# Normalizer of the RG-LRU layer computed in a pass of its own, with one square root per channel tile and direction

## The chip, the cores and the metric

The kernel runs on the 8 cores of one Trainium2 chip, one batch element to a core, with no exchange between cores. The metric is the device time of one execution, in microseconds (us), of the slowest core. The names of the engines in the rows are PE (TensorE, matrix multiply), PEld (its weight loads), DVE (VectorE), ACT (ScalarE, the activation functions), POOL (GpSimd) and SP (SyncE, which here only issues transfers).

## The reference, cut to what matters

Two layers work on 2048 latent tokens and 256 context tokens. Layer 0 is a gated linear recurrence with state expansion and is not touched. Layer 1 is a Griffin RG-LRU in both directions, `d` = 0 (forward) and 1 (backward):

```python
def coeffs(xb, d):
    r  = sigmoid(einsum(xh, w_a[d]) + b_a[d])
    ig = sigmoid(einsum(xh, w_x[d]) + b_x[d])
    log_a = -RG_C * r * softplus(-lam[d])
    a = exp(log_a)
    u = sqrt(-expm1(2.0 * log_a)) * (ig * xb)
    return a, u
# h[t] = a[t] * h[t-1] + u[t], over 256 context and then 2048 latent tokens, per direction
# y = (h_forward + h_backward) * silu(g), then the output projection
```

`E` is 2048 channels in 8 heads of 256; `w_a` and `w_x` are block diagonal, 256 x 256 for each head.

## The kernel before

Channels lie on the 128 partitions and tokens along the free dimension. All tiles that matter are slices of one SBUF tensor, `arena`, which is why the rows name only `arena`. `pb` stands for the eight PSUM banks, handed out in turn by `newbank`.

A small scheduler (`Prog`) records every operation with the keys it reads and writes, in the order in which the Python code emits them. Each engine's queue is that order. Before an instruction it puts a semaphore wait for each operation that it depends on, unless an earlier wait of the same engine already covers it. Dependences on the engine's own earlier operations count as well (except on PE), so an instruction that reads what its own engine has just written, or overwrites what it has just read, also waits on a semaphore. Nothing reorders the queues.

Layer 1 runs over 8 heads (`hh`). The head prologue goes over two channel tiles of 128 (`a`): projection matmuls (line 770), evacuation by ACT (774, 777, 778), gate product on DVE (779), the convolution on DVE (784 and 787, three taps) and a cast to bf16 on POOL (790). Then come four groups, one for each channel tile (`ao`) and direction `d`, each over five token blocks: one of 256 tokens and four of 512. `order` is 0, 1, 2, 3, 4 forward and 0, 4, 3, 2, 1 backward. In a block:

- PE computes two banks of coefficients (812), emitted one block ahead by `emit_coef`;
- ACT computes `tr_` = tanh (821) and `tig` = tanh (822) from the banks, then from `tr_` the tiles `tth` = tanh (825), `ta` = exp (826, the decay a) and `ta2` = exp (827);
- DVE computes `ts_` = (`ta2` + 1) * `tth` (828), ACT takes its square root in place (830), DVE computes `tu` from `tig` and the convolved input (831), and POOL multiplies `tu` by `ts_` (834);
- DVE scans (839 forward, 849 backward). Backward, POOL copies the carry (852) and adds forward and backward states into `tsum` (856), and DVE multiplies by the gate and writes the permuted result to `O1` (862).

Every one of the tiles `tr_`, `tig`, `ta`, `ta2`, `tth`, `ts_`, `tu`, `thb`, `tsum` is a single buffer. The square root needs another activation table than tanh and exp, so an ACT_TABLE_LOAD, which the program's source does not show, stands ahead of each square root and ahead of the next tanh. The coefficient weights `axb` of a head have two buffers, loaded by a transfer on POOL's queue (757) at the head's start.

Of the kernel before, what the change touches and what calls it, by code (L numbers as in the profile page):

```python
# [180 lines left out]
def build_nc(dbg=False, stop_after=None):  # L181
# [20 lines left out]
    with contextlib.ExitStack() as st:  # L202
# [521 lines left out]
        if stop_after is None:  # L724
# [25 lines left out]
            for hh in range(8):  # L750
                wb = rgwb[0]
                wk = "rgwb0"
                ab = axb[hh % 2]
# [40 lines left out]
                for ao in range(2):  # L794
                    ct = 2 * hh + ao
                    for d in (0, 1):
# [8 lines left out]
                        def emit_coef(bi, ao=ao, d=d, ab=ab, ak=ak):  # L805
                            s0, sz = LB[bi]
                            ba, ka = newbank()
                            bx, kx = newbank()
                            for (bk, bkey, axi) in ((ba, ka, 0), (bx, kx, 1)):
# [5 lines left out]
                            return (ba, ka, bx, kx)  # L815

                        nxt = emit_coef(order[0])
                        for step, bi in enumerate(order):
                            s0, sz = LB[bi]
                            ba, ka, bx, kx = nxt  # L820
                            P.act(lambda e, ba=ba, sz=sz, hb_a=hb_a: e.activation(out=tr_[:, 0:sz], in_=ba[:, 0:sz], func=AF.Tanh, bias=hb_a, scale=0.5), r=ka + ["rgvh"], w=["tr"])  # L821
                            P.act(lambda e, bx=bx, sz=sz, hb_x=hb_x: e.activation(out=tig[:, 0:sz], in_=bx[:, 0:sz], func=AF.Tanh, bias=hb_x, scale=0.5), r=kx + ["rgvh"], w=["tig"])
                            if step + 1 < len(order):
                                nxt = emit_coef(order[step + 1])
                            P.act(lambda e, sz=sz, chh=chh: e.activation(out=tth[:, 0:sz], in_=tr_[:, 0:sz], func=AF.Tanh, bias=chh, scale=chh), r=["tr", "chhv"], w=["tth"])
                            P.act(lambda e, sz=sz, clq=clq: e.activation(out=ta[:, 0:sz], in_=tr_[:, 0:sz], func=AF.Exp, bias=clq, scale=clq), r=["tr", "clqv"], w=["ta"])
                            P.act(lambda e, sz=sz, cl=cl: e.activation(out=ta2[:, 0:sz], in_=tr_[:, 0:sz], func=AF.Exp, bias=cl, scale=cl), r=["tr", "clv"], w=["ta2"])  # L827
                            P.dve(lambda e, sz=sz: e.scalar_tensor_tensor(out=ts_[:, 0:sz], in0=ta2[:, 0:sz], scalar=1.0, in1=tth[:, 0:sz], op0=ALU.add, op1=ALU.mult),  # L828
                                  r=["ta2", "tth"], w=["ts"])
                            P.act(lambda e, sz=sz: e.activation(out=ts_[:, 0:sz], in_=ts_[:, 0:sz], func=AF.Sqrt), r=["ts"], w=["ts"])  # L830
# [84 lines left out]
```

How the kernel before makes its waits and increments, by code:

```python
                def body(eng):  # L131
                    for i, o in enumerate(ops):
                        if o["eng"] != ename:
                            continue
                        for s, v in waits[i]:
                            eng.wait_ge(sems[s], v)
                        if o["fn"] is None:
                            continue
                        ins = o["fn"](eng)
                        if i in sig:
                            ins.then_inc(sems[sig[i][0]], 16 if o["dma"] else 1)
```

## Time and profile before

| | |
|---|---|
| runs shown | 4561.39 and 4574.63 us, median 4568.01 us |
| profiled execution, its own time | 4562.52 us |
| its span on the slowest core (core 4) | 4561.0 us; the eight cores 4543.1 to 4561.0 us |
| ACT busy | 2088.4 us (46%), 3219 instructions |
| PE busy | 2197.2 us (48%) |
| DVE busy | 1868.2 us (41%), 3050 instructions |
| POOL busy | 1269.5 us (28%), 1986 instructions |
| chain of work that ended last, by engine | ACT 24%, DVE 21%, issue 21%, PE 16%, POOL 11%, DMA 6% |
| group part of layer 1 and head prologues | from about 2760 us to 4386 us of the span |

The page shows one execution on the slowest core. A group row gives line, engine and operation, then what is written and read, the count, the busy time, the mean of one in ns, and the idle time of the engine just before, with what ended it. A timeline row gives the start in us, how long it took, engine, line and operation; in brackets stands how long the engine had been idle and what released it. A releaser is inferred from semaphore events.

### The profile page before, as it was taken

What the parts mean: (1) busy time and instruction counts of PE and PEld (TensorE: products, weight loads), DVE (VectorE), ACT (ScalarE), POOL (GpSimd) and SP (SyncE); (2) the same over time, 40 slices, a digit from 0 to 9 for tenths busy, and PEclk for the clock granted to TensorE, in tenths of its full rate; (3) what the DMA queues carried; (4) which work ended last, traced back from release to release, by engine and by line L of the source; (5) the groups of instructions that cost most, each with busy time, mean ns of one, the idle gap of its engine ahead of it and who ended that gap; (6) DMA issues with size and microseconds to landing.
All of it is one profiled execution on the core that took longest, in us unless ns stands there. A gap on an engine that the chain in (4) does not pass through costs nothing.

```text
span 4561.0 us, 39165 instructions; the slowest of 8 cores (4543.1 to 4561.0 us)
## 1 busy us (share of the span) xinstructions
PE 2197.2 (48%) x10278; PEld 1062.2 (23%) x10432; DVE 1868.2 (41%) x3050; ACT 2088.4 (46%) x3219; POOL 1269.5 (28%) x1986
## 2 busy tenths in 40 slices
PE   4255665555665555665556734234242433424155
PEld 1133332323333333333333211011010101101022
DVE  2344343444344344343442244454453545445333
ACT  1334433344433344433340034766768676676721
POOL 0045433345333355333440001222221222222200
PEclk7567776667766667766677856566565656656578
DMA  4200000000000000000004521000000000000032
GB/s 89 63 12 12 9 4 12 12 12 12 1 12 12 12 12 12 1 12 12 12 1 110 149 74 33 0 14 5 9 14 0 14 0 14 5 9 5 0 83 102
DMA packets 22550, 111.74 MB, mean 24 GB/s; under 512 B 2742, under 2 KB 2870, under 8 KB 17210
## 3 DMA queue, kind: packets, MB, share of 16 engines
q0 software_dynamic: 6912, 54.53, 6.7%
q1 hardware_dynamic: 15420, 54.70, 3.6%
q8 instruction: 88, 1.44, 0.1%
q14 instruction: 130, 1.06, 0.1%
HBM read 145.92 MB, written 17.83 MB: 36 GB/s over the span
## 4 chain that ended last, share of the span: by engine, by line
ACT 24%; DVE 21%; issue 21%; PE 16%; POOL 11%; DMA 6%; DVEq 1%; ACTq 0%; SPq 0%; POOLq 0%
PE pb L529 4%; POOL arena L587 3%; DMA arena<-x 3%; DVE arena L828 2%; POOL arena L834 2%; ACT L821 2%; DVE arena L787 2%; ACT arena L830 2%; ACT L538 2%; DVE arena L849 2%; DVE arena L831 2%; DVE arena L651 2%; PE pb L770 2%; POOL arena L856 2%; POOL arena L585 2%
## 5 line engine op out<-in xcount | busy, mean ns | idle before, releaser
L529 PE MATMUL pb<-arena 128*128 128x512 bf16 (+1 forms) x3136 | 739.1, 401 | 152.4 <-ACT arena L538 131.1
L812 PE MATMUL pb<-arena 128*128 128x512 bf16 (+1 forms) x627 | 250.6, 550 | 836.5 <-ACT arena L821 678.2
L555 POOL TENSOR_SCALAR arena<-arena 128x512 f32<-128x512 f32 (+1 forms) x160 | 219.8, 1389 | 1246.0 <-ACT arena L554 1246.0
L529 PEld LDWEIGHTS pb<-arena 128*128 128x128 bf16 x3200 | 344.2, 109 | 534.7 <-issue 273.8
L834 POOL TENSOR_TENSOR arena<-arena 128x512 f32<-128x512 f32 (+1 forms) x160 | 184.6, 1154 | 879.1 <-ACT arena L830 878.6
L770 PE MATMUL pb<-arena 128*128 128x512 bf16 (+1 forms) x1129 | 296.8, 427 | 172.6 <-ACT arena L821 128.3
L830 ACT ACT_TABLE_LOAD x160 | 205.3, 1283 | 277.6 <-DVE arena L828 276.7
L700 ACT ACTIVATE arena<-pb 128x512 bf16<-128x512 f32 (+1 forms) x80 | 44.3, 554 | 608.1 <-PE pb L698 608.1
L601 PE MATMUL pb<-ident,arena 128*128 128x128 bf16 x864 | 101.4, 246 | 418.8 <-POOL arena L587 376.4
L812 PEld LDWEIGHTS pb<-arena 128*128 128x128 bf16 x640 | 65.1, 118 | 1018.6 <-issue 1012.2
L443 PE MATMUL pb<-arena 128*128 128x512 bf16 x1066 | 245.6, 390 | 112.3 <-DMA arena<-rgwo 70.7
L552 DVE TENSOR_SCALAR arena<-arena,small 128x512 f32<-128x512 f32 (+1 forms) x160 | 78.2, 519 | 530.1 <-ACT arena L544 529.8
L583 ACT ACTIVATE arena<-arena 128x512 f32<-128x512 f32 (+1 forms) x160 | 93.9, 587 | 345.6 <-DVE arena L579 243.3
L692 PE MATMUL pb<-arena 128*128 128x128 bf16 x288 | 82.7, 287 | 285.7 <-DVE arena L685 285.7
L770 PEld LDWEIGHTS pb<-arena 128*128 128x128 bf16 x1152 | 124.4, 111 | 347.7 <-issue 260.8
L828 DVE SCALAR_TENSOR_TENSOR arena<-arena 128x512 f32<-128x512 f32 (+1 forms) x160 | 113.8, 711 | 219.3 <-ACT arena L827 219.3
L821 ACT ACT_TABLE_LOAD x152 | 195.0, 1283 | 12.5 <-PE pb L812 10.0
L862 DVE SCALAR_TENSOR_TENSOR arena<-arena 128x512 bf16<-128x512 f32 x64 | 156.4, 2444 | 105.7 <-POOL arena L856 105.7
L649 POOL TENSOR_SCALAR arena<-arena,small 128x128 bf16<-128x128 f32 x544 | 189.3, 365 | 0.1
L651 DVE SCALAR_TENSOR_TENSOR arena<-arena,small,pb 128x128 f32<-128x128 f32 x544 | 177.3, 347 | 19.8 <-ACT small L624 8.6
L587 POOL TENSOR_TENSOR arena<-arena 128x512 bf16<-128x512 f32 (+1 forms) x160 | 184.9, 1156 | 0.3 <-issue 0.3
L585 POOL TENSOR_TENSOR arena<-arena 128x512 bf16<-128x512 f32 (+1 forms) x160 | 184.6, 1154 | 0.3 <-issue 0.3
(153 smaller groups left out, 4804.3 us busy)
## 6 DMA issues: line engine op xcount, KB each, us to landing
arena<-x SPq DMA_DIRECT2D x64, 512.0 KB, 4.0
arena<-hgw POOLq DMA_DIRECT2D x16, 1280.0 KB, 9.8
arena<-adaw POOLq DMA_DIRECT2D x12, 1024.0 KB, 9.8
x<-arena SPq DMA_DIRECT2D x16, 512.0 KB, 2.9
arena<-rgw POOLq DMA_DIRECT2D x8, 1024.0 KB, 8.1
out<-arena SPq DMA_DIRECT2D x16, 512.0 KB, 2.9
arena<-hgwo POOLq DMA_DIRECT2D x2, 2048.0 KB, 22.8
arena<-rgax POOLq DMA_DIRECT2D x8, 512.0 KB, 5.3
```

The costliest lines, as they stand in the source:

```text
L443: P.pe(lambda e, bk=bk, ec=ec, half=half, col0=col0: e.matmul(bk[:, :], lhsT=Oall[:, ec, col0:col0 + 128], rhs=wo[:, ec, half * 512:(half ...
L529: P.pe(lambda e, bk=bk, wb=wb, kc=kc, jj=jj, s0=s0, sz=sz: e.matmul(bk[:, 0:sz], lhsT=wb[:, kc, jj * 128:(jj + 1) * 128], rhs=hT[:, kc, s0 ...
L555: P.pool(lambda e, sg=sg, sz=sz: e.tensor_scalar(out=sg[:, 0:sz], in0=sg[:, 0:sz], scalar1=-1.0, scalar2=1.0, op0=ALU.mult, op1=ALU.add), ...
L585: P.pool(lambda e, e1=e1, d=d, s0=s0, sz=sz: e.tensor_tensor(out=Qd[d][:, s0:s0 + sz], in0=q32[:, 0:sz], in1=e1[:, 0:sz], op=ALU.mult), r= ...
L587: P.pool(lambda e, e2=e2, sg=sg, d=d, s0=s0, sz=sz: e.tensor_tensor(out=Kd[d][:, s0:s0 + sz], in0=sg[:, 0:sz], in1=e2[:, 0:sz], op=ALU.mul ...
L651: P.dve(lambda e, bk=bk, sl=sl, tcur=tcur, tprev=tprev, rcol=rcol: e.scalar_tensor_tensor(out=tcur, in0=tprev, scalar=rcol, in1=bk[:, sl * ...
L770: P.pe(lambda e, bk=bk, wb=wb, a=a, kc=kc, co=co, s0=s0, sz=sz: e.matmul(bk[:, 0:sz], lhsT=wb[:, a, kc, co:co + 128], rhs=hT1[:, kc, s0:s0 ...
L812: P.pe(lambda e, bk=bk, ab=ab, q=q, ao=ao, ic=ic, s0=s0, sz=sz: e.matmul(bk[:, 0:sz], lhsT=ab[:, q, ao * 128:(ao + 1) * 128], rhs=xcb[:, i ...
L821: P.act(lambda e, ba=ba, sz=sz, hb_a=hb_a: e.activation(out=tr_[:, 0:sz], in_=ba[:, 0:sz], func=AF.Tanh, bias=hb_a, scale=0.5), r=ka + ["r ...
L828: P.dve(lambda e, sz=sz: e.scalar_tensor_tensor(out=ts_[:, 0:sz], in0=ta2[:, 0:sz], scalar=1.0, in1=tth[:, 0:sz], op0=ALU.add, op1=ALU.mul ...
L830: P.act(lambda e, sz=sz: e.activation(out=ts_[:, 0:sz], in_=ts_[:, 0:sz], func=AF.Sqrt), r=["ts"], w=["ts"])
L834: P.pool(lambda e, sz=sz: e.tensor_tensor(out=tu[:, 0:sz], in0=tu[:, 0:sz], in1=ts_[:, 0:sz], op=ALU.mult), r=["tu", "ts"], w=["tu"])
```

## The change

The normalizer's square root leaves the block loop. Each group now has two passes. Pass 1 goes over the five blocks in the order 0 to 4: PE computes the `w_a` bank alone, ACT computes `tr_`, `tth` and `ta2`, and DVE writes the radicand into a new tile `s2all` of 2304 columns. Then ACT takes one square root over all 2304 columns in place. Pass 2 goes over the blocks in scan order, computes the `w_a` bank and `tr_` again, and `tig`, `ta`, `tu` as before; POOL multiplies by a slice of `s2all`. To make room, `ts_` and `tsum` go (the sum of the two directions is now written in place into `thb`), and `axb` has one buffer, whose load for the next head is issued at the end of the head.

```diff
-            axb = [A.bf16(8 * 256).rearrange("p (q n) -> p q n", n=256) for _ in range(2)]
+            axb = [A.bf16(8 * 256).rearrange("p (q n) -> p q n", n=256)]
-            ts_ = A.f32(512); tu = A.f32(512); thb = A.f32(512); tsum = A.f32(512)
+            tu = A.f32(512); thb = A.f32(512)
+            s2all = A.f32(NT)
...
-                ab = axb[hh % 2]
+                ab = axb[0]
-                P.dma(lambda e, ab=ab, hh=hh: e.dma_start(out=ab, in_=rgax_d[hh]), w=[ak], q="pool")
+                if hh == 0:
+                    P.dma(lambda e, ab=ab, hh=hh: e.dma_start(out=ab, in_=rgax_d[hh]), w=[ak], q="pool")
...
+                        nxt = emit_coef(0, False)
+                        for bi in range(5):
+                            s0, sz = LB[bi]
+                            (ba, ka), = nxt
+                            P.act(... activation(out=tr_[:, 0:sz], in_=ba[:, 0:sz], func=AF.Tanh, bias=hb_a, scale=0.5), r=ka + ["rgvh"], w=["tr"])
+                            if bi + 1 < 5:
+                                nxt = emit_coef(bi + 1, False)
+                            P.act(... activation(out=tth[:, 0:sz], in_=tr_[:, 0:sz], func=AF.Tanh, bias=chh, scale=chh), r=["tr", "chhv"], w=["tth"])
+                            P.act(... activation(out=ta2[:, 0:sz], in_=tr_[:, 0:sz], func=AF.Exp, bias=cl, scale=cl), r=["tr", "clv"], w=["ta2"])
+                            P.dve(... scalar_tensor_tensor(out=s2all[:, s0:s0 + sz], in0=ta2[:, 0:sz], scalar=1.0, in1=tth[:, 0:sz], op0=ALU.add, op1=ALU.mult),
+                                  r=["ta2", "tth"], w=["s2_%d" % bi])
+                        s2k = ["s2_%d" % b_ for b_ in range(5)]
+                        P.act(lambda e: e.activation(out=s2all[:, :], in_=s2all[:, :], func=AF.Sqrt), r=s2k, w=s2k)
+                        nxt = emit_coef(order[0], True)
                         for step, bi in enumerate(order):
...
-                            P.act(... out=tth ... Tanh ...)
-                            P.act(... out=ta2 ... Exp ...)
-                            P.dve(... out=ts_ ...)
-                            P.act(... activation(out=ts_[:, 0:sz], in_=ts_[:, 0:sz], func=AF.Sqrt), r=["ts"], w=["ts"])
...
-                            P.pool(... in0=tu[:, 0:sz], in1=ts_[:, 0:sz], op=ALU.mult), r=["tu", "ts"], w=["tu"])
+                            P.pool(... in0=tu[:, 0:sz], in1=s2all[:, s0:s0 + sz], op=ALU.mult), r=["tu", "s2_%d" % bi], w=["tu"])
...
-                                    P.pool(... out=tsum[:, 0:sz], in0=thb[:, 0:sz], in1=hf[:, l0:l0 + sz], op=ALU.add),
-                                           r=["thb", "hf%d" % bi], w=["tsum"])
+                                    P.pool(... out=thb[:, 0:sz], in0=thb[:, 0:sz], in1=hf[:, l0:l0 + sz], op=ALU.add),
+                                           r=["thb", "carry", "hf%d" % bi], w=["thb"])
...
+                if hh + 1 < 8:
+                    P.dma(lambda e, ab=ab, hh=hh: e.dma_start(out=ab, in_=rgax_d[hh + 1]), w=[ak], q="pool")
```

ACT's queue in the middle of a group, with the waits of each instruction (`s_pe`, `s_act`, `s_dve`, `s_pool` are the engines' semaphores; table loads are not in these listings). Before, a block of 512 tokens and the start of the next:

```order
L821 ACTIVATE arena<-pb,rgvh 128x512 [waits s_pe]
L822 ACTIVATE arena<-pb,rgvh 128x512 [waits s_pe,s_dve]
L825 ACTIVATE arena<-arena,small 128x512 [waits s_act]
L826 ACTIVATE arena<-arena,small 128x512 [waits s_dve]
L827 ACTIVATE arena<-arena,small 128x512
L830 ACTIVATE arena<-arena 128x512 [waits s_dve]
L821 ACTIVATE arena<-pb,rgvh 128x512 [waits s_pe]
```

Now, the end of pass 1 (two blocks, lines 825, 828, 829), the square root (833) and the start of pass 2 (838, 839, 842):

```order
L825 ACTIVATE arena<-pb,rgvh 128x512 [waits s_pe,s_act]
L828 ACTIVATE arena<-arena,small 128x512 [waits s_dve,s_act]
L829 ACTIVATE arena<-arena,small 128x512
L825 ACTIVATE arena<-pb,rgvh 128x512 [waits s_pe,s_act]
L828 ACTIVATE arena<-arena,small 128x512 [waits s_dve,s_act]
L829 ACTIVATE arena<-arena,small 128x512
L833 ACTIVATE arena<-arena 128x2304 [waits s_dve]
L838 ACTIVATE arena<-pb,rgvh 128x256 [waits s_pe]
L839 ACTIVATE arena<-pb,rgvh 128x256 [waits s_pe]
L842 ACTIVATE arena<-arena,small 128x256 [waits s_act]
L838 ACTIVATE arena<-pb,rgvh 128x512 [waits s_pe,s_act]
L839 ACTIVATE arena<-pb,rgvh 128x512 [waits s_pe,s_dve]
```

The square root and the load ahead of it stood in every block; now they stand once, behind the fifth radicand, and all of pass 2 is queued behind them. In pass 1 the first tanh has a new wait on ACT itself, and the second waits for DVE's radicand of the block before.

DVE's queue from the first block of a backward group (the two scans are 849 before and 861 now, the write to `O1` 862 and 874). Before:

```order
L828 SCALAR_TENSOR_TENSOR arena<-arena 128x256 [waits s_act]
L831 SCALAR_TENSOR_TENSOR arena<-arena 128x256
L849 SCALAR_TENSOR_TENSOR arena<-arena 128x256 [waits s_pool]
L828 SCALAR_TENSOR_TENSOR arena<-arena 128x512 [waits s_act]
L831 SCALAR_TENSOR_TENSOR arena<-arena 128x512
L849 SCALAR_TENSOR_TENSOR arena<-arena,small 128x512 [waits s_pool]
L862 SCALAR_TENSOR_TENSOR arena<-arena 128x16x32 [waits s_pool]
```

Now (830 is the radicand, 843 is `tu`):

```order
L830 SCALAR_TENSOR_TENSOR arena<-arena 128x256 [waits s_act]
L830 SCALAR_TENSOR_TENSOR arena<-arena 128x512 [waits s_act] x4
L843 SCALAR_TENSOR_TENSOR arena<-arena 128x256 [waits s_act]
L861 SCALAR_TENSOR_TENSOR arena<-arena 128x256 [waits s_act,s_pool]
L843 SCALAR_TENSOR_TENSOR arena<-arena 128x512 [waits s_dve,s_act]
L861 SCALAR_TENSOR_TENSOR arena<-arena,small 128x512 [waits s_pool,s_act]
L874 SCALAR_TENSOR_TENSOR arena<-arena 128x16x32 [waits s_pool]
```

All five radicands have moved ahead of the first scan of their group and stand directly behind the last DVE operation of the group before. The `tu` operation of a block has a wait on DVE's own scan of the block before.

POOL's queue in a backward group, the multiplication of a block, the carry copy and the sum. Before:

```order
L834 TENSOR_TENSOR arena<-arena 128x512 [waits s_act,s_dve]
L852 COPY small<-arena 128x1 [waits s_dve]
L856 TENSOR_TENSOR arena<-arena 128x512
L834 TENSOR_TENSOR arena<-arena 128x512 [waits s_act,s_dve]
L852 COPY small<-arena 128x1 [waits s_dve]
```

Now:

```order
L846 TENSOR_TENSOR arena<-arena 128x512 [waits s_dve]
L864 COPY small<-arena 128x1 [waits s_dve]
L868 TENSOR_TENSOR arena<-arena 128x512 [waits s_pool]
L846 TENSOR_TENSOR arena<-arena 128x512 [waits s_dve]
L864 COPY small<-arena 128x1 [waits s_dve]
```

The order is the same. The multiplication no longer waits for ACT, and the sum has a new wait for POOL's own carry copy, because it overwrites the tile that the copy reads.

## Rows read from the trace of the kernel before

**Rows 1.** Groups of instructions by form, layer 1: costs of the pieces
```profile
L812 PE MATMUL pb<-arena 128*128 128x512 bf16 x499 | 220.4, 597 | 654.0 <-ACT arena L821 582.1 <-POOL arena L790 56.8 <-ACT arena L830 8.4
L830 ACT ACT_TABLE_LOAD x160 | 205.3, 1283 | 277.6 <-DVE arena L828 276.7 <-DVE arena L831 0.9
L821 ACT ACT_TABLE_LOAD x152 | 195.0, 1283 | 12.5 <-PE pb L812 10.0
...
L821 ACT ACTIVATE arena<-pb,rgvh 128x512 f32<-128x512 f32 x128 | 87.9, 687 | 1.5
...
L834 POOL TENSOR_TENSOR arena<-arena 128x256 f32<-128x256 f32 x32 | 23.2, 725 | 120.5 <-ACT arena L830 120.0 <-DVE arena L831 0.4
...
L821 ACT ACTIVATE arena<-pb,rgvh 128x256 f32<-128x256 f32 x32 | 15.1, 473 | 43.3 <-PE pb L812 43.0
...
L830 ACT ACTIVATE arena<-arena 128x256 f32<-128x256 f32 x32 | 13.3, 416 | 0.4
...
L849 DVE TENSOR_TENSOR_SCAN arena<-arena 128x256 f32<-128x256 f32 x16 | 11.1, 691 | 40.0 <-POOL arena L834 40.0
```

**Rows 2.** Timeline of a forward block of 512 tokens: start, duration, engine, line
```profile
2830.37 0.81 ACT L825 ACTIVATE arena<-arena,small 128x512 f32<-128x512 f32 x1
...
2831.78 0.81 ACT L827 ACTIVATE arena<-arena,small 128x512 f32<-128x512 f32 x1
2832.69 0.69 DVE L828 SCALAR_TENSOR_TENSOR arena<-arena 128x512 f32<-128x512 f32 x1 [1.93 <-ACT arena L827]
...
2833.46 1.28 ACT L830 ACT_TABLE_LOAD   x1 [0.87 <-DVE arena L828]
2834.75 0.63 ACT L830 ACTIVATE arena<-arena 128x512 f32<-128x512 f32 x1
...
2835.59 1.26 POOL L834 TENSOR_TENSOR arena<-arena 128x512 f32<-128x512 f32 x1 [6.22 <-ACT arena L830]
2836.70 0.69 ACT L821 ACTIVATE arena<-pb,rgvh 128x512 f32<-128x512 f32 x1
2836.95 1.28 DVE L839 TENSOR_TENSOR_SCAN arena<-arena 128x512 f32<-128x512 f32 x1 [2.97 <-POOL arena L834]
```

**Rows 3.** Timeline of a backward block of 512 tokens, to the next sum's use
```profile
2865.72 1.28 DVE L849 TENSOR_TENSOR_SCAN arena<-arena,small 128x512 f32<-128x512 f32 x1 [2.97 <-POOL arena L834]
...
2867.14 0.18 POOL L852 COPY small<-arena 128x1 f32<-128x1 f32 x1 [1.52 <-DVE arena L849]
2867.28 1.26 POOL L856 TENSOR_TENSOR arena<-arena 128x512 f32<-128x512 f32 x1
...
2868.65 2.44 DVE L862 SCALAR_TENSOR_TENSOR arena<-arena 128x512 bf16<-128x512 f32 x1 [1.64 <-POOL arena L856]
2870.70 0.90 DVE L828 SCALAR_TENSOR_TENSOR arena<-arena 128x512 f32<-128x512 f32 x1
...
2878.08 2.44 DVE L862 SCALAR_TENSOR_TENSOR arena<-arena 128x512 bf16<-128x512 f32 x1 [1.64 <-POOL arena L856]
```

**Rows 4.** Timeline, two dependent ACT instructions in a row (norm of layer 1)
```profile
2731.23 0.20 ACT L373 ACTIVATE small<-small 128x1 f32<-128x1 f32 x1
2731.52 0.20 ACT L374 ACTIVATE small<-small 128x1 f32<-128x1 f32 x1
```

**Rows 5.** Timeline, first and last instructions of the groups of the first head
```profile
2820.44 1.28 ACT L821 ACT_TABLE_LOAD   x1 [1.21 <-PE pb L812]
...
2851.90 1.28 DVE L839 TENSOR_TENSOR_SCAN arena<-arena 128x512 f32<-128x512 f32 x1 [2.97 <-POOL arena L834]
...
2896.96 2.44 DVE L862 SCALAR_TENSOR_TENSOR arena<-arena 128x512 bf16<-128x512 f32 x1 [1.64 <-POOL arena L856]
2899.02 0.63 DVE L828 SCALAR_TENSOR_TENSOR arena<-arena 128x256 f32<-128x256 f32 x1
...
2933.26 1.28 DVE L839 TENSOR_TENSOR_SCAN arena<-arena 128x512 f32<-128x512 f32 x1 [2.97 <-POOL arena L834]
```

**Rows 6.** DMA issues by line: KB each, us from issue to landing
```profile
arena<-rgax POOLq DMA_DIRECT2D x8, 512.0 KB, 5.3
```

More of the change, by code:

```diff
@@ L803, in build_nc, with emit_coef @@
                         chh = chhv[:, ct, d:d + 1]
-                        def emit_coef(bi, ao=ao, d=d, ab=ab, ak=ak):
+                        def emit_coef(bi, both, ao=ao, d=d, ab=ab, ak=ak):
                             s0, sz = LB[bi]
-                            ba, ka = newbank()
-                            bx, kx = newbank()
-                            for (bk, bkey, axi) in ((ba, ka, 0), (bx, kx, 1)):
+                            res = []
+                            for axi in ((0, 1) if both else (0,)):
+                                bk, bkey = newbank()
                                 for ic in range(2):
@@ L814, in emit_coef @@
                                         start=(ic == 0), stop=(ic == 1)), r=[ak] + xcbk(bi), w=bkey)
-                            return (ba, ka, bx, kx)
-                        nxt = emit_coef(order[0])
+                                res.append((bk, bkey))
+                            return res
+                        nxt = emit_coef(0, False)
+                        for bi in range(5):
+                            s0, sz = LB[bi]
+                            (ba, ka), = nxt
+                            P.act(lambda e, ba=ba, sz=sz, hb_a=hb_a: e.activation(out=tr_[:, 0:sz], in_=ba[:, 0:sz], func=AF.Tanh, bias=hb_a, scale=0.5), r=ka + ["rgvh"], w=["tr"])
+                            if bi + 1 < 5:
+                                nxt = emit_coef(bi + 1, False)
+                            P.act(lambda e, sz=sz, chh=chh: e.activation(out=tth[:, 0:sz], in_=tr_[:, 0:sz], func=AF.Tanh, bias=chh, scale=chh), r=["tr", "chhv"], w=["tth"])
+                            P.act(lambda e, sz=sz, cl=cl: e.activation(out=ta2[:, 0:sz], in_=tr_[:, 0:sz], func=AF.Exp, bias=cl, scale=cl), r=["tr", "clv"], w=["ta2"])
+                            P.dve(lambda e, sz=sz, s0=s0: e.scalar_tensor_tensor(out=s2all[:, s0:s0 + sz], in0=ta2[:, 0:sz], scalar=1.0, in1=tth[:, 0:sz], op0=ALU.add, op1=ALU.mult),
+                                  r=["ta2", "tth"], w=["s2_%d" % bi])
+                        s2k = ["s2_%d" % b_ for b_ in range(5)]
+                        P.act(lambda e: e.activation(out=s2all[:, :], in_=s2all[:, :], func=AF.Sqrt), r=s2k, w=s2k)
+                        nxt = emit_coef(order[0], True)
                         for step, bi in enumerate(order):
                             s0, sz = LB[bi]
-                            ba, ka, bx, kx = nxt
+                            (ba, ka), (bx, kx) = nxt
                             P.act(lambda e, ba=ba, sz=sz, hb_a=hb_a: e.activation(out=tr_[:, 0:sz], in_=ba[:, 0:sz], func=AF.Tanh, bias=hb_a, scale=0.5), r=ka + ["rgvh"], w=["tr"])
@@ L823, in build_nc @@
                             if step + 1 < len(order):
-                                nxt = emit_coef(order[step + 1])
-                            P.act(lambda e, sz=sz, chh=chh: e.activation(out=tth[:, 0:sz], in_=tr_[:, 0:sz], func=AF.Tanh, bias=chh, scale=chh), r=["tr", "chhv"], w=["tth"])
+                                nxt = emit_coef(order[step + 1], True)
                             P.act(lambda e, sz=sz, clq=clq: e.activation(out=ta[:, 0:sz], in_=tr_[:, 0:sz], func=AF.Exp, bias=clq, scale=clq), r=["tr", "clqv"], w=["ta"])
[L827 to L830, printed above, removed]
                             P.dve(lambda e, sz=sz, ao=ao, s0=s0: e.scalar_tensor_tensor(out=tu[:, 0:sz], in0=tig[:, 0:sz], scalar=1.0, in1=xc[:, ao, s0:s0 + sz],
```

11 lines of the change are left out of this document (6 added, 5 removed).

## The prediction

> **What bounds the kernel now.** I read the groups by form first, then the timeline of two blocks of layer 1. Everything ahead of the groups of layer 1 and everything behind them is untouched, so only the 32 groups (8 heads, two channel tiles, two directions) count. The first thing to see is the price of changing the activation table: 160 loads ahead of the square root and 152 ahead of the next tanh, 1.283 us each, some 400 us together [rows 1]. The reader is tempted to subtract most of that. The timeline says what it is really part of.
>
> Forward, a block is one ring through all engines. ACT starts `tth` at 2830.37, `ta2` at 2831.78 (so successive activations start 0.705 us apart and overlap by 0.105), DVE forms the radicand 0.10 us after `ta2` ends, ACT gets it 0.08 us after DVE ends, loads the table (1.28), takes the root (0.63) and is back at the next block's `tr_` at 2836.70 [rows 2]. That is 6.33 us, and with `tr_` and `tig` in front (0.687 - 0.105 = 0.58 each [rows 1]) 7.49 us for a block. POOL's multiplication (1.26) and the scan (1.28) hang off the side of this ring and don't lengthen it. So forward ACT with its loads sets the pace.
>
> Backward, the write to `O1` starts at 2868.65 and again at 2878.08, 9.43 us apart [rows 3]. Here the ring runs through DVE and POOL as well: `O1` start to radicand end 2.05 + 0.90, hand-over 0.08, load 1.29, root 0.63, then 0.21 to POOL, 1.26, 0.10, scan 1.28, 0.14 to the carry copy, 0.14 to the sum, 1.26, 0.11: together 9.45, as measured [rows 2, 3]. It goes round because DVE's queue is in order: the next radicand stands behind the write to `O1`, which waits for the scan and the sum.
>
> **What is removed and added.** Two table changes for a group instead of ten: 64 loads in place of the 312 of the rows, 248 x 1.283 = 318 us of ACT. The roots go from 128 x 0.63 + 13.3 = 94 us to 32 long ones. From 256 to 512 columns a root grows from 0.416 to 0.63 us, 0.214 for 256 columns [rows 1, 2], so 2304 columns take 0.63 + 7 x 0.214 = 2.13 us, 68 us in all. `tr_` is computed twice: +87.9 + 15.1 = 103 us [rows 1]. ACT is busy about 241 us less. But it is also split into two passes that can't overlap: pass 2 waits for the root, the root for the fifth radicand, and all of pass 1's radicands but the first stand, in effect, behind the last DVE work of the previous group. What used to run beside the scans now runs ahead of them.
>
> *Pass 1, one block of 512.* Through DVE: `tth` to `ta2` 0.705, `ta2` 0.81, 0.10, radicand 0.69, 0.08 back to the next `tth` (it overwrites what the radicand reads): 2.38 us. Through ACT alone: the next `tr_` now waits until `ta2` has ended; two dependent activations stand 0.09 us apart instead of overlapping (2731.43 to 2731.52 [rows 4]): 0.705 + 0.81 + 0.09 + 0.69 + 0.09 = 2.38 us. The two agree, so I take 2.38. If the waits cost nothing at all it is 0.58 + 0.705 + 0.705 = 1.99. From the second block's `tth` to the fifth radicand's end: 2.30 + 3 x 2.38 = 9.44 us.
>
> *Root and first block of pass 2.* 0.08 + 1.29 (load) + 2.13 + 1.32 (load, as from 2835.38 to 2836.70 [rows 2]) + `tr_` 0.37 + `tig` 0.47 + 0.10 + `tu` about 0.40 (less than the 0.69 of 512 columns, scaled a little above the scan's ratio) + 0.14 + POOL 0.725 + 0.10 + scan 0.69 [rows 1 to 3] = 7.82 us. Together with pass 1: 17.26 us, during which no other scan runs.
>
> *Pass 2, forward.* ACT has three activations for a block and is early; the ring is now DVE and POOL, because `tu` is one buffer and the scan must have read it: 0.09 + 0.69 + 0.14 + 1.26 + 0.10 + 1.28 = 3.56 us, four times 14.24.
>
> *Pass 2, backward.* From `O1` start: 2.95 to the end of the DVE operation behind it (now `tu`), 0.14 + 1.26 + 0.10 + 1.28 for product and scan, 0.14 + 0.18 + 0.09 + 1.26 + 0.11 for copy, sum and hand-over. The sum is written in place, so it waits for the copy to end; I take ACT's gap of 0.09 for POOL's, which makes 0.13 more than the 0.14 from copy to sum now [rows 3]. 7.51 us a block. The first 512 block takes 3.56 and then 1.78 to its `O1`: 5.34 + 3 x 7.51 = 27.87 us.
>
> **The four groups of a head** [rows 5], each against its own stretch of before:
> - first forward group: from the first 512-column bank (2820.44) 0.78 + 17.26 + 14.24 = 32.28, before 2853.18 - 2820.44 = 32.74: -0.46. It gains least because its first block used to hide behind POOL's cast.
> - backward: from the last forward scan 0.48 + 17.26 + 27.87 = 45.61, before 2896.96 - 2853.18 = 43.78: +1.83, twice.
> - second forward group: from the start of the last `O1` write, 2.06 + 0.63 + 0.08 + 17.26 + 14.24 = 34.27, before 2934.54 - 2896.96 = 37.58: -3.31.
>
> Sum for a head -0.46 + 1.83 - 3.31 + 1.83 = -0.11 us, for eight -1 us. Costed at nothing: the added `w_a` matmuls (PE works up to eight banks ahead; price below if not), and the single `axb` buffer: its load is issued at the same place behind the last sum, lands in 5.3 us [rows 6], and the next head's projections and convolutions lie between. Uncovered it would be 7 x 5.3 = 37 us. The head prologue keeps its length, since it hangs on DVE behind the last `O1` write.
>
> **Rule against rows.** The rows price a table change at one load of 1.28 us plus 0.01 to 0.04 of gaps [rows 2]. The Trainium skill, "ScalarE: Activation LUTs", section "What ACT_TABLE_LOAD costs", puts a switch at about 2.66 us, the load and a drain of 1.38 us. No such drain is seen ahead of the load in this trace, the 0.87 us of idle time there is the radicand and its hand-over. By that page each group's two remaining switches would cost 2.8 us more than I have, 88 us over 32 groups, but the switches that go, eight of ten, would give back four times as much; the sum goes by the rows.
>
> **The rivals.**
> - *ACT is the bound throughout* (chance 0.05). Then the time falls by what ACT loses, 318 + 94 - 68 - 103 = 241 us, to about 4327. For it: ACT is the busiest engine of the ring forward. Against: it already waits 276.7 us for the radicand [rows 1], and in the new order it waits for DVE in every block of both passes. The Trainium skill has the rule for this in the same page, section "Table sets: the hidden batching unit": batch activations by set, all exps and then all roots. By its 2.66 us a switch the gain would be more than twice the 318 us.
> - *Pass 1 runs at ACT's issue pace* (0.08). If the waits cost less than a real gap, 128 blocks gain up to 2.38 - 1.99 = 0.39 us, 50 us, giving about 4517. Against: the overwritten `tth` has a real DVE round trip.
> - *PE no longer works ahead in pass 1* (0.07, the other side). A bank is used up every 2.4 us instead of two every 7.5, and 15 banks a group share the same eight. If PE started a bank only when ACT asked, two matmuls of 0.597 us [rows 1] would join each 512 block: 128 x 1.2 = 154 us, about 4721. It decides from 0.71 us a block on (91 us over 128). Against: ACT's idle time for PE at `tr_` is 43.0 us [rows 1], found where a head starts, and PE's order keeps all of pass 1 eight banks ahead.
> - That the change doesn't remove the loads is excluded as a rival of weight: tanh and exp follow each other today without a load between them [rows 2].
>
> **How the numbers follow.** My forecast (0.80) is no change: the profiled execution took 4562.5 us, 5.5 below the median of the runs shown; 4562.5 - 1 = 4561.5 against its own time is 4567 against the median. The bounds: -50 us for pass 1 at issue pace and -8 if POOL's wait is free; upwards, a DVE operation that overlaps other work takes 0.90 instead of 0.69 [rows 3], and 0.21 on the 128 radicands and 64 forward `tu` would be +40 us. The range is 4515 to 4610. A measurement of this kernel can tell about 2%, 91 us. Faster by more than that has 0.05 (first rival), slower 0.07 (third), within it 0.88.
>
> **What would show it.** ACT busy down by some 240 us with the span unchanged; 64 table loads in layer 1; roots of 2.1 us; radicands 2.4 us apart in pass 1; forward scans 3.6 us and `O1` writes 7.5 us apart; about 17 us without a scan in each group; the second forward group of a head shorter, both backward groups longer. I am wrong if pass-1 blocks are near 2.0 or above 3 us, if ACT idles for PE inside pass 1, or if pass 1 overlaps the previous group's scans.

## The result

The changed kernel took 4596.2 us, median of 11 runs (4589.9 to 4628.8), against 4570.2 us for the kernel before (10 runs). The ratio is 1.0073 with a 95% interval of 1.0048 to 1.0098: 22 to 45 us slower. That is under 1%, but clear of the noise, and I had forecast no change (-1 us), with 4596 inside my range.

The page of the kernel after (ACT's share fell, the chain that ended last hardly changed):

```profile
span 4597.1 us, 40832 instructions; the slowest of 8 cores (4575.7 to 4597.1 us)
...
PE 2382.4 (52%) x10752; PEld 1089.7 (24%) x10752; DVE 1870.0 (41%) x3050; ACT 1872.0 (41%) x2996; POOL 1272.5 (28%) x1986
...
ACT 22%; DVE 22%; issue 21%; PE 17%; POOL 11%; DMA 6%; DVEq 1%; ACTq 0%; SPq 0%; POOLq 0%
```

ACT is busy 216 us less than before and the kernel is no faster. The groups by form answer to [rows 1]: two table loads a group, and roots of 2.12 us (DVE's radicands and ACT's `tth` stand first).

```profile
L828 ACT ACTIVATE arena<-arena,small 128x512 f32<-128x512 f32 x128 | 104.0, 813 | 96.3 <-DVE arena L830 95.4
...
L830 DVE SCALAR_TENSOR_TENSOR arena<-arena 128x512 f32<-128x512 f32 x128 | 88.6, 692 | 257.7 <-ACT arena L829 257.7
...
L833 ACT ACTIVATE arena<-arena 128x2304 f32<-128x2304 f32 x32 | 67.9, 2122 | 0.4
...
L833 ACT ACT_TABLE_LOAD x32 | 41.1, 1283 | 27.9 <-DVE arena L830 27.9
L838 ACT ACT_TABLE_LOAD x32 | 41.1, 1283 | 0.6
```

The idle time ahead of the radicands (257.7 us) and ahead of `tth` (95.4) is pass 1's ring: each waits for the other. A timeline of the second `tth`, the second half of pass 1 and the start of pass 2 in the first forward group (line 825 `tr_`, 828 `tth`, 829 `ta2`, 830 radicand, 833 root, 838 and 839 pass 2's tanhs, 843 `tu`, 846 product, 851 scan); it answers to [rows 2]:

```profile
2835.52 0.81 ACT L828 ACTIVATE arena<-arena,small 128x512 f32<-128x512 f32 x1
...
2842.06 0.69 ACT L825 ACTIVATE arena<-pb,rgvh 128x512 f32<-128x512 f32 x1
2842.07 0.69 DVE L830 SCALAR_TENSOR_TENSOR arena<-arena 128x512 f32<-128x512 f32 x1 [1.77 <-ACT arena L829]
...
2842.92 0.81 ACT L828 ACTIVATE arena<-arena,small 128x512 f32<-128x512 f32 x1 [0.17 <-DVE arena L830]
...
2844.54 0.69 DVE L830 SCALAR_TENSOR_TENSOR arena<-arena 128x512 f32<-128x512 f32 x1 [1.77 <-ACT arena L829]
2845.31 1.28 ACT L833 ACT_TABLE_LOAD   x1 [0.87 <-DVE arena L830]
2846.60 2.12 ACT L833 ACTIVATE arena<-arena 128x2304 f32<-128x2304 f32 x1
...
2852.38 0.69 DVE L851 TENSOR_TENSOR_SCAN arena<-arena 128x256 f32<-128x256 f32 x1 [0.98 <-POOL arena L846]
...
2856.91 0.69 DVE L843 SCALAR_TENSOR_TENSOR arena<-arena 128x512 f32<-128x512 f32 x1 [0.17 <-DVE arena L851]
2857.74 1.26 POOL L846 TENSOR_TENSOR arena<-arena 128x512 f32<-128x512 f32 x1 [2.40 <-DVE arena L843]
...
2859.11 1.28 DVE L851 TENSOR_TENSOR_SCAN arena<-arena 128x512 f32<-128x512 f32 x1 [1.51 <-ACT arena L839]
...
2862.77 1.28 DVE L851 TENSOR_TENSOR_SCAN arena<-arena 128x512 f32<-128x512 f32 x1 [1.51 <-ACT arena L839]
```

Radicands are about 2.46 us apart and forward scans 3.66 us; from the second `tth` at 2835.52 until 2852.38, some 17 us, nothing scans. A backward block (861 scan, 864 carry copy, 868 sum, 874 write to `O1`) and the boundaries of the groups of the first head, to be laid beside [rows 3, 5]:

```profile
2834.74 0.69 ACT L825 ACTIVATE arena<-pb,rgvh 128x512 f32<-128x512 f32 x1 [7.91 <-PE pb L815]
...
2866.43 1.28 DVE L851 TENSOR_TENSOR_SCAN arena<-arena 128x512 f32<-128x512 f32 x1 [1.51 <-ACT arena L828]
...
2897.17 0.18 POOL L864 COPY small<-arena 128x1 f32<-128x1 f32 x1 [1.52 <-DVE arena L861]
...
2897.50 1.26 POOL L868 TENSOR_TENSOR arena<-arena 128x512 f32<-128x512 f32 x1
...
2898.87 2.44 DVE L874 SCALAR_TENSOR_TENSOR arena<-arena 128x512 bf16<-128x512 f32 x1 [1.83 <-POOL arena L868]
...
2906.45 2.45 DVE L874 SCALAR_TENSOR_TENSOR arena<-arena 128x512 bf16<-128x512 f32 x1 [1.83 <-POOL arena L868]
...
2914.04 2.44 DVE L874 SCALAR_TENSOR_TENSOR arena<-arena 128x512 bf16<-128x512 f32 x1 [1.82 <-POOL arena L868]
...
2947.76 1.28 DVE L851 TENSOR_TENSOR_SCAN arena<-arena 128x512 f32<-128x512 f32 x1 [1.51 <-ACT arena L828]
```

The groups therefore took (before, predicted, after): first forward 32.74, 32.28, 2867.71 - 2834.74 = 32.97; backward 43.78, 45.61, 2914.04 - 2867.71 = 46.33; second forward 37.58, 34.27, 2949.04 - 2914.04 = 35.00. Each is 0.7 us longer than I had worked out.

To see what the change itself does I take the time from the first radicand to the end of the span, as a mean over the eight cores, and call it the changed part. Before it took 1741.3 us, after 1766.3 us: +25.0 us. Its last 199 to 203 us, behind the last write to `O1`, are the same work in every kernel of this document and vary by that much, so 2 or 3 us in the changed part say little.

### The profile page after: what moved, and what is told of

Its sections match the earlier page's. It is cut to its first block, busy times and chain, and to the rows that moved or that the text cites. A ratio compares the mean times of both kernels' runs of the same rounds, so it can differ in the third digit from the quotient of the medians.

```text
span 4597.1 us, 40832 instructions; the slowest of 8 cores (4575.7 to 4597.1 us)
## 1 busy us (share of the span) xinstructions
PE 2382.4 (52%) x10752; PEld 1089.7 (24%) x10752; DVE 1870.0 (41%) x3050; ACT 1872.0 (41%) x2996; POOL 1272.5 (28%) x1986
## 4 chain that ended last, share of the span: by engine, by line
ACT 22%; DVE 22%; issue 21%; PE 17%; POOL 11%; DMA 6%; DVEq 1%; ACTq 0%; SPq 0%; POOLq 0%
PE pb L529 4%; POOL arena L587 3%; DMA arena<-x 3%; POOL arena L846 2%; ACT arena L829 2%; PE pb L773 2%; DVE arena L830 2%; DVE arena L861 2%; DVE arena L790 2%; ACT L538 2%; POOL arena L868 2%; DVE arena L651 2%; POOL arena L585 2%; DVE arena L579 2%; DVE arena L851 2%
## 5 line engine op out<-in xcount | busy, mean ns | idle before, releaser
L529 PE MATMUL pb<-arena 128*128 128x512 bf16 (+1 forms) x3200 | 798.7, 422 | 141.1 <-ACT arena L538 131.1
L815 PE MATMUL pb<-arena 128*128 128x512 bf16 (+1 forms) x960 | 390.7, 542 | 826.1 <-ACT arena L838 357.1
L529 PEld LDWEIGHTS pb<-arena 128*128 128x128 bf16 x3200 | 356.8, 113 | 565.3 <-issue 391.7
L815 PEld LDWEIGHTS pb<-arena 128*128 128x128 bf16 x960 | 84.9, 113 | 1128.5 <-issue 1122.8
L773 PE MATMUL pb<-arena 128*128 128x512 bf16 (+1 forms) x1152 | 272.3, 397 | 107.6 <-DVE arena L782 45.4
L830 DVE SCALAR_TENSOR_TENSOR arena<-arena 128x512 f32<-128x512 f32 (+1 forms) x160 | 103.4, 646 | 257.7 <-ACT arena L829 257.7
L842 ACT ACTIVATE arena<-arena,small 128x512 f32<-128x512 f32 (+1 forms) x160 | 123.2, 770 | 182.7 <-DVE arena L861 102.8
L843 DVE SCALAR_TENSOR_TENSOR arena<-arena 128x512 f32<-128x512 f32 (+1 forms) x160 | 112.2, 702 | 198.5 <-ACT arena L839 184.0
L773 PEld LDWEIGHTS pb<-arena 128*128 128x128 bf16 x1152 | 117.1, 105 | 264.0 <-issue 163.2
```

The source lines that it names most:

```text
L529: P.pe(lambda e, bk=bk, wb=wb, kc=kc, jj=jj, s0=s0, sz=sz: e.matmul(bk[:, 0:sz], lhsT=wb[:, kc, jj * 128:(jj + 1) * 128], rhs=hT[:, kc, s0 ...
L773: P.pe(lambda e, bk=bk, wb=wb, a=a, kc=kc, co=co, s0=s0, sz=sz: e.matmul(bk[:, 0:sz], lhsT=wb[:, a, kc, co:co + 128], rhs=hT1[:, kc, s0:s0 ...
L830: P.dve(lambda e, sz=sz, s0=s0: e.scalar_tensor_tensor(out=s2all[:, s0:s0 + sz], in0=ta2[:, 0:sz], scalar=1.0, in1=tth[:, 0:sz], op0=ALU.a ...
```

## The experiments

My theory after the result: the passes run one after the other, as predicted, and each round trip between two engines, or of an engine with itself, is a few hundredths of a microsecond dearer than the rows that I had taken for it. The rivals: the excess comes from work that the change doesn't touch, or from PE, or the loads had never been worth what I took off.

**Is the excess in the changed part?** Both kernels once more, unedited, for a second profile each.

> The kernel before once more, for a second profile. In the first pair of profiles the changed part (from the first radicand on, mean of the eight cores) took 25.0 us longer in the kernel after, and the unchanged part ahead of it 7.5 us longer (2813.0 before, 2820.5 after). Theory 'the part ahead only varies': here the first radicand comes anywhere from 2810 to 2830 us, and the changed part takes 1741 us within 3. Rival 'the change also slows what lies ahead of it': the first radicand is again near 2813.

> The kernel after once more. Theory 'the part ahead only varies': first radicand 2810 to 2830 us, with no fixed distance to the kernel before on the same chip; the changed part 1766 us within 3. Rival: near 2820 again and above the kernel before by about 7.

The first start of the radicand on core 0, the row of that line in the second profile of each kernel (durations min, median, max, then first and last start):

```profile
L828 DVE SCALAR_TENSOR_TENSOR arena<-arena x160: 418/693/916, 2836.8 to 4371.8; 128x512 f32<-128x512 f32 x128, 128x256 f32<-128x256 f32 x32
```

```profile
L830 DVE SCALAR_TENSOR_TENSOR arena<-arena x160: 398/692/694, 2817.9 to 4346.4; 128x512 f32<-128x512 f32 x128, 128x256 f32<-128x256 f32 x32
```

This time the kernel before was the later one to arrive there: its mean over the cores was 2832.4 us, after 2820.9. The changed part took 1742.4 and 1767.5 us. So the part ahead varies by some 20 us from execution to execution whatever the kernel, and the change costs 25 us, twice measured. The traces show what the part ahead goes with: in this execution of the kernel before, core 3, with a granted TensorE clock of 0.65 and 0.64 in the two halves of the first 2800 us, came to its first radicand at 2849.8 us, and core 6, at 0.68 and 0.69, at 2813.4 us. The changed part took both about the same, 1739.7 and 1742.9 us. The timed runs give 22 to 45 us, which holds it.

**What were the loads worth where they stood?** The kernel before, with the root replaced by a function of the table that is already loaded. It leaves out the square root, so its normalizer is a wrong one; only its time is of use.

```diff
-  P.act(... e.activation(out=ts_[:, 0:sz], in_=ts_[:, 0:sz], func=AF.Sqrt), ...)
+  P.act(... e.activation(out=ts_[:, 0:sz], in_=ts_[:, 0:sz], func=AF.Exp), ...)
```

> The kernel before with exp in place of the square root, so that no table change is needed in the blocks (the normalizer is therefore not the reference's). It prices the table loads where they stood. Theory 'loads on the ring': forward both loads of a block were on the ring, 7.48 us becomes 4.9; backward only the one ahead of the root was, the other ran beside DVE, 9.44 becomes 8.2. Per head 2 x (4 x 2.6 + 2.4) + 2 x 6.5 = 39 us, in all about 310 us less than before, near 4260 us. Rival 'DVE and POOL would have taken over': the forward block falls only to 6 us or more and the time by less than 150 us.

Ratio 0.9465 (0.9435 to 0.9496), that is 244 us less; the changed part 1498.5 us, 243 less. I had expected 310. The backward block came out as expected (8.17 us); the forward one stopped at 5.99:

```profile
2838.05 0.63 ACT L830 ACTIVATE arena<-arena 128x512 f32<-128x512 f32 x1 [0.89 <-DVE arena L828]
...
2838.88 1.27 POOL L834 TENSOR_TENSOR arena<-arena 128x512 f32<-128x512 f32 x1 [4.72 <-ACT arena L830]
...
2840.25 1.28 DVE L839 TENSOR_TENSOR_SCAN arena<-arena 128x512 f32<-128x512 f32 x1 [1.70 <-POOL arena L834]
2841.63 0.81 ACT L826 ACTIVATE arena<-arena,small 128x512 f32<-128x512 f32 x1 [1.10 <-DVE arena L839]
...
2844.04 0.63 ACT L830 ACTIVATE arena<-arena 128x512 f32<-128x512 f32 x1 [0.89 <-DVE arena L828]
```

Without the loads ACT is back at `ta` (826) before the scan of the previous block has released it, and `ta2`, the radicand and the root are queued behind it: root, product, scan, `ta`, `ta2`, radicand, root is the next ring, 2838.05 to 2844.04. So some 400 us of load time were worth 243 us on the path. That is a yardstick for batching and not a strict bound, since batching keeps 64 loads but also takes the root itself off the blocks' ring. Against it the second pass gave back 243 + 25 = 268 us.

**Does the second pass cost so much because nothing runs beside it?** The same two passes, same loads, but pass 1 of a group is emitted block by block inside pass 2 of the group before it, within a head. It needs a tile more, `tr2` for pass 1's `tr_`, and the convolution's input tiles for the radicands of every other group. The edit in words:

```diff
-  pass 1 of g: 5 x (w_a bank, tr_, tth, ta2, radicand); root of g; pass 2 of g: 5 x (tr_, tig, ta, tu, product, scan, ...)
+  pass 1 of group 0, root
+  pass 2 of g, block b: tr_, tig, tu, radicand(g+1, b-1), [tr2, tth, ta2](g+1, b), ta, product, scan, ...
+  root of g+1 after its fifth radicand; odd groups' radicands lie in xr_c and xr_l
```

> The kernel after, but the first pass of a group (its w_a banks, three activations and radicands) is emitted block by block inside the second pass of the group before it, within a head; the radicands of odd groups lie in the convolution's input tiles, which are free then. Same arithmetic, same number of table loads as after. Theory 'the passes run one after the other': the loss is that nothing scans during pass 1 and the root (17.5 us in each of 32 groups); hidden in three groups of four, forward blocks become ACT-bound at about 4.5 us, backward blocks stay near 7.6, and a head falls from 200 to about 165 us, in all some 280 us less, near 4310 us (-5 to -6%). Rival 'ACT is full': the added activations lengthen the backward ring too and a head falls by less than 10 us.

Ratio 0.9751 (0.9721 to 0.9781), 114 us less; the changed part 1627.6 us. The direction holds, the size is half of what I expected. Its timeline, backward blocks (829, 830 and 831 are `tr2`, `tth` and `ta2` of the next group, 836 its radicand, 884 is `ta`, 889 the product, 904 the scan, 917 the write to `O1`):

```profile
2902.34 2.44 DVE L917 SCALAR_TENSOR_TENSOR arena<-arena 128x512 bf16<-128x512 f32 x1 [1.83 <-POOL arena L911]
...
2905.22 0.67 DVE L836 SCALAR_TENSOR_TENSOR arena<-arena 128x512 f32<-128x512 f32 x1
2905.44 1.41 POOL L889 TENSOR_TENSOR arena<-arena 128x512 f32<-128x512 f32 x1 [3.20 <-DVE arena L875]
2906.05 0.81 ACT L830 ACTIVATE arena<-arena,small 128x512 f32<-128x512 f32 x1 [4.98 <-DVE arena L836]
...
2907.47 0.80 ACT L884 ACTIVATE arena<-arena,small 128x512 f32<-128x512 f32 x1
...
2908.44 1.28 DVE L904 TENSOR_TENSOR_SCAN arena<-arena,small 128x512 f32<-128x512 f32 x1 [2.54 <-ACT arena L884]
...
2911.54 2.44 DVE L917 SCALAR_TENSOR_TENSOR arena<-arena 128x512 bf16<-128x512 f32 x1 [1.82 <-POOL arena L911]
```

The product was done by then (at about 2906.85), but the scan waits for `ta`, which I had put last on ACT, behind a `tth` that waits 4.98 us for a radicand behind the `O1` write. The block takes 9.20 us for that, the forward one 5.30. So I moved `ta` ahead, and the last radicand and the root of the next group behind the last scan:

```diff
-  tr_, tig, tu, radicand(g+1, b-1), [tr2, tth, ta2](g+1, b), ta, product, scan
+  tr_, tig, tu, ta, radicand(g+1, b-1), [tr2, tth, ta2](g+1, b), product, scan
-  last radicand and root of g+1 ahead of the last product and scan of g
+  last radicand and root of g+1 behind the last scan of g
```

> The interleaved kernel of the earlier run, with ACT's decay (ta) ahead of the three activations of the next group's first pass, and the last radicand and the root behind the last scan. In that run the scan waited for ta, ta stood in ACT's queue behind tth of the first pass, and that waited for a radicand queued on DVE behind the O1 write: forward blocks 5.30, backward 9.21 us. Theory 'the order on ACT's queue took the gain': forward blocks fall to ACT's own 4.6 us, backward ones to the ring of DVE and POOL, 7.6 us; a head loses 2 x 2.8 + 6.4 = 12 us more, in all some 95 us, near 4360 us (-4.6%). Rival 'the added load on ACT and DVE is the cause': backward stays above 8.8 and the gain is under 30 us.

Ratio 0.9562 (0.9530 to 0.9593), 4379 us; the changed part 1550.1 us, 216 less than the kernel after and 191 less than the kernel before. The step itself gave 77 us where I had expected 95. Backward writes to `O1` are now 7.73 us apart, 8.02 for the last one of the group, forward scans about 4.2:

```profile
2890.76 2.45 DVE L920 SCALAR_TENSOR_TENSOR arena<-arena 128x512 bf16<-128x512 f32 x1 [1.83 <-POOL arena L914]
...
2898.49 2.44 DVE L920 SCALAR_TENSOR_TENSOR arena<-arena 128x512 bf16<-128x512 f32 x1 [1.83 <-POOL arena L914]
...
2906.33 2.13 ACT L844 ACTIVATE arena<-arena 128x2304 f32<-128x2304 f32 x1
2906.51 2.45 DVE L920 SCALAR_TENSOR_TENSOR arena<-arena 128x512 bf16<-128x512 f32 x1 [1.55 <-POOL arena L914]
...
2920.48 1.28 DVE L891 TENSOR_TENSOR_SCAN arena<-arena 128x512 f32<-128x512 f32 x1 [1.23 <-POOL arena L886]
...
2924.70 1.28 DVE L891 TENSOR_TENSOR_SCAN arena<-arena 128x512 f32<-128x512 f32 x1 [1.23 <-POOL arena L886]
```

The root of the next group (844) runs beside the last `O1` write. With the same arithmetic and the same loads, the order of the queues, with the tiles that it needs, moves the kernel from 0.7% slower to 4.4% faster. How much of the last step is `ta` and how much the root's place has no run of its own.

**Which round trips had I priced too low?** First the order of the waits: an instruction with several waits has one queued behind the other.

```diff
-            waits[i] = list(wm.items())
+            late = "dve" if o["eng"] in ("act", "dve") else None
+            waits[i] = sorted(wm.items(), key=lambda kv: kv[0] == ("eng", late))
```

> The kernel after, with nothing changed but the order of the semaphore waits ahead of an ACT or DVE instruction that has several: the wait for DVE's semaphore now stands last. Theory 'second wait': in the changed kernel an instruction that is released by DVE and has another wait queued behind that one starts 0.15 to 0.18 us after DVE ends, where one with a single wait starts 0.08 to 0.10 after. With DVE's wait last, pass-1 blocks go from 2.46 to about 2.39 us and forward scans from 3.66 to about 3.59 us apart, backward blocks stay at 7.59; together about 32 x 4 x 0.07 + 16 x 5 x 0.07 = 15 us less than the kernel after, so about +0.3 to +0.4% against before instead of +0.7%. Rival 'the gap belongs to the pair of engines': blocks stay at 2.46 and 3.66 and the time stays that of the kernel after.

Ratio 1.0061 (1.0035 to 1.0087), which can't be told from the kernel after's 1.0073; the changed part 1764.0 us, 2.3 less where I had expected 15. In the trace (829 is `tth`, 844 `tu`, 847 the product, 852 and 862 the scans) the theory holds for `tu` and for the most part fails for `tth`:

```profile
2845.01 0.69 DVE L831 SCALAR_TENSOR_TENSOR arena<-arena 128x512 f32<-128x512 f32 x1 [1.75 <-ACT arena L830]
2845.83 0.81 ACT L829 ACTIVATE arena<-arena,small 128x512 f32<-128x512 f32 x1
...
2860.74 1.28 DVE L852 TENSOR_TENSOR_SCAN arena<-arena 128x512 f32<-128x512 f32 x1 [1.51 <-ACT arena L840]
...
2862.13 0.69 DVE L844 SCALAR_TENSOR_TENSOR arena<-arena 128x512 f32<-128x512 f32 x1
...
2864.34 1.28 DVE L852 TENSOR_TENSOR_SCAN arena<-arena 128x512 f32<-128x512 f32 x1 [1.51 <-ACT arena L840]
...
2899.29 1.26 POOL L847 TENSOR_TENSOR arena<-arena 128x512 f32<-128x512 f32 x1 [3.20 <-DVE arena L844]
...
2900.72 1.28 DVE L862 TENSOR_TENSOR_SCAN arena<-arena,small 128x512 f32<-128x512 f32 x1 [1.58 <-POOL arena L847]
```

Scan end to `tu` went from 0.18 us (2856.73 to 2856.91 in the kernel after) to 0.11, and the forward block from 3.66 to 3.60, because the other wait had long been met. `tth` starts 0.13 us after the radicand's end, from 0.16: its two waits, for the radicand and for ACT's own `tr_`, are met within 0.02 us of each other. That whichever stands last still has to be gone through is my reading; no run separates it.

The edit also cost something that I had not foreseen. The backward scan waits for DVE's last `O1` write, for `ta` and for POOL's product, which comes last. In the kernel after POOL's wait stood last and the scan started 0.11 us after the product (2903.23 to 2903.34); here DVE's, long met, stands behind it, and the scan starts 0.17 us after (2900.55 to 2900.72). `O1` writes went from 7.59 to 7.65 us apart, where I had expected them to stay. In the kernel after itself the first 512 block of each backward group has ACT's wait behind POOL's, as the listing of DVE's queue shows, and starts 0.17 us after the product too. That is the same theory in the other direction: here a wait behind the one that is met last costs some 0.07 us whichever engine it is for, so a fixed rule by engine is not enough.

Then pass 1 with two sets of tiles, so that a block waits for nothing of the block before:

```diff
+  (xr1, kr1), (xh1, kh1), (xe1, ke1) = ((tr_, "tr"), (tth, "tth"), (ta2, "ta2")) if bi % 2 == 0 else ((tig, "tig"), (ta, "ta"), (tu, "tu"))
-  tr_, tth, ta2 in the three activations and the radicand of pass 1
+  xr1, xh1, xe1
```

> The kernel after with two sets of tiles in pass 1: odd blocks use tig, ta and tu in place of tr_, tth and ta2, so that no activation of a block waits for the radicand or the activations of the block before it. Theory 'the waits of the single buffers set pass 1': the block goes from 2.46 us to ACT's issue pace, 0.58 + 0.70 + 0.70 + one wait of 0.1 to 0.2 for the tanh that reads its own engine's result = 2.1 us, 32 x 4 x 0.35 = 45 us less than the kernel after, about 0.25% under before. Rival 'DVE or PE sets pass 1': the block stays above 2.35 us, the gain is under 15 us.

Ratio 0.9968 (0.9945 to 0.9992), the changed part 1720.0 us, 46 less than after; expected was 45. The total agrees better than its parts: radicands are 2.19 us apart, where 2.1 was expected, and on the mean of the cores the second forward groups alone give 23.5 of the 46 us, not a quarter:

```profile
2841.89 0.69 DVE L831 SCALAR_TENSOR_TENSOR arena<-arena 128x512 f32<-128x512 f32 x1 [1.49 <-ACT arena L830]
...
2844.08 0.69 DVE L831 SCALAR_TENSOR_TENSOR arena<-arena 128x512 f32<-128x512 f32 x1 [1.50 <-ACT arena L830]
```

**The sum in place.** The kernel after with `tsum` as a tile of its own again, as before the change:

```diff
-  P.pool(... out=thb ... ALU.add), r=["thb", "carry", "hf%d" % bi], w=["thb"])
+  P.pool(... out=tsum ... ALU.add), r=["thb", "hf%d" % bi], w=["tsum"])
```

> The kernel after with the sum of the two directions written to a tile of its own (tsum) again, so that POOL's sum no longer waits for the carry copy. Theory: copy to sum goes back from 0.33 to 0.14 us, O1 writes from 7.59 to 7.41 us apart, 64 x 0.18 = 12 us less than the kernel after. Rival: the sum's wait is hidden or the extra time comes from writing in place, blocks stay at 7.59 us or change by something else.

Ratio 1.0041 (1.0023 to 1.0060); the changed part 1755.0 us, 11.3 less. `O1` writes are 7.39 us apart:

```profile
2882.60 2.44 DVE L874 SCALAR_TENSOR_TENSOR arena<-arena 128x512 bf16<-128x512 f32 x1 [1.64 <-POOL arena L868]
...
2889.99 2.44 DVE L874 SCALAR_TENSOR_TENSOR arena<-arena 128x512 bf16<-128x512 f32 x1 [1.64 <-POOL arena L868]
```

At last both small repairs on top of the interleaved kernel, the wait order as above (not shown again) and the sum, written into the forward state's tile:

```diff
-  P.pool(... out=thb ... ALU.add), r=["thb", "carry", "hf%d" % bi], w=["thb"])
+  P.pool(... out=hf[:, l0:l0 + sz] ... ALU.add), r=["thb", "hf%d" % bi], w=["hf%d" % bi])
```

> The same as the run with ta first, and the sum of the directions written into the forward state's tile instead of in place of the backward one (so POOL's sum doesn't wait for the carry copy, as in the run with the sum apart), and DVE's semaphore wait last. Theory: backward O1 writes 0.2 us closer, 7.6 to 7.4, 64 x 0.2 = 13 us, and 0.07 us on forward scans where DVE still sets them (not in interleaved forward groups, which ACT sets): in all 13 to 20 us less than the run with ta first, near 4345 us. Rival: backward blocks are by then set by ACT and nothing more is gained.

The changed part fell to 1542.7 us, 7.4 less and not the 13 to 20 expected; the time stayed at 4379 us, ratio 0.9577 (0.9535 to 0.9619). Backward scans are 7.53 us apart, so the 0.2 us is there as expected. On the mean of the cores the backward groups took 12.5 us less, and the forward groups 5.1 us more; which of the two edits lengthened those is not separated. In the timed runs these repairs can't be seen.

## Why the prediction was wrong

Its structure held. ACT's loads went, pass 1 and the root stand alone ahead of the scans (I said about 17 us, it is 2835.52, the second block's `tth`, to 2853.07, the first scan's end: 17.6), the second forward group became shorter and the backward ones longer. The root took 2.12 us (said 2.13), the stretch from the fifth radicand to the first scan's end 2845.23 to 2853.07 = 7.84 (said 7.82). None of the rivals came true. For the one on the other side the waits of ACT on PE at pass 1's `tr_` are the row (total us, times, longest):

```profile
ACT arena L825 <- PE pb L815: 106.1, 16, 7.9
```

These are 16 waits, two for each head, at its start behind the projections and POOL's cast, as before; inside pass 1 PE was always ahead. The single `axb` buffer's load doesn't appear among the waits.

What failed is the size of the hand-over terms, and because a gain and a loss of some 250 us each nearly cancelled, they decided the result:

- *"0.08 back to the next `tth`"* and *"the two agree, so I take 2.38"*. The 0.08 was measured at a table load [rows 2], which has one wait. `tth` has two, and starts 0.16 after the radicand; and two rings that agree were taken for one, where the instruction has to pass both waits. The block is 2.46. From the second `tth` to the fifth radicand's end 9.71 us instead of 9.44: 0.27 x 32 = 9 us. The size is measured; that the second wait is its cause is argued, since the wait order brought `tth` only to 0.13.
- *"0.09" from the scan to the `tu` behind it*. Taken from ACT's own gap [rows 4]; on DVE with two waits it is 0.18. The block is 3.66, not 3.56: four in each of 16 forward groups and one in each backward group, 0.1 x 80 = 8 us.
- *"I take ACT's gap of 0.09 for POOL's"* between carry copy and sum: it is 0.15 (2897.35 to 2897.50). 0.06 x 64 = 4 us. I had priced the in-place sum at 0.13 a block, 8 us; it is 0.19 in the rows (0.33 from copy to sum instead of 0.14), and the run with the sum apart got 11 us back.

Together 21 of the 26 us between my -1 and the measured +25. Part of the rest is that I priced the first head alone. Over all heads and cores the four groups of a head came out at +0.46, +2.56, -2.28 and +2.36 us against before, where I had -0.46, +1.83, -3.31 and +1.83; the second forward group, for one, took 37.36 us before in the mean, and 37.58 in the head that I used. Of my bounds, the lower one (-50 us, waits for nothing) needs a second set of tiles, and with it the kernel gained 46 (with the 8 us beside it the sum would have given 4509, and I wrote 4515); the upper one (+40 us) stood on DVE operations of 0.90 us, which did not occur in pass 1 (0.692 in the mean), and held for the wrong reason. In all three places the instruction started later than the one that I had the term from, so the three errors add up.

My expectation of ACT's busy time was 241 us less; it is 216. The loads fell by more than I had: before, eight more stood at line 778, one for each head, which my 312 left out, and one of these is left, so 255 went and not 248. Added up, ACT's instructions are 249 us shorter. But overlaps of successive activations are counted once in the busy time, and they shrank from 140 to 108 us, since more activations now wait for each other. 249 - 32 = 216 us, up to rounding.

The rule of the Trainium skill that I weighed ("ScalarE: Activation LUTs", section "Table sets: the hidden batching unit", batch activations by table set) counts the loads rightly: two a group, 64, are left in this trace. What they are worth is decided by the place of pass 1 in the queues: against the kernel before, the changed part is 191 us shorter or 25 us longer with the same number of loads.

## What to carry to other kernels

Price a removed stall by the ring it lies on, and then price the ring that is left: 400 us of table loads were 243 us on the path. Where batching splits a loop in two, the second loop must run beside something, or it gives the gain back; put it into the tail of other work, and put what the path waits for first in the engine's queue. And where large terms cancel, take each hand-over from an instruction with the same waits: a wait behind the one that is met last cost some 0.07 us here, and such hundredths, repeated in 160 blocks, made the difference between no change and 25 us.

## What the runs showed of the hardware that I had not expected

- An instruction released by a semaphore starts later when it has another wait behind the one that is met last: DVE's `tu` behind its own scan 0.18 us with two waits in the wrong order, 0.11 with the late one last; the backward scan behind POOL's product 0.11 us with the late wait last, 0.17 with one behind it.
- On the same engine, a dependent instruction starts 0.09 us after the end of the other on ACT, 0.15 on POOL (carry copy to sum).
- The part of the kernel ahead of the change, with the same instructions, reached the first radicand between 2813 and 2832 us (means over eight cores, eleven profiles of kernels with the same instructions there), so a single profile can't show a difference under 20 us in the whole span; the changed part repeated within 1.2 us. Within one execution the cores with the lower granted clock came later (0.64 to 0.65 at 2849.8 us, 0.68 to 0.69 at 2813.4 us).
